# A hybrid encoder step on one core: activation and output buffers moved to 128 bytes past a multiple of 256

### What does this kernel compute?

```python
D_MODEL, SEQ, DEC_SEQ, DEPTH, D_FF = 1024, 512, 64, 2, 2816   # 512 + 64 = 576 tokens

def swiglu_ffn(h, g, w_in, w_out):
    gate, up = jnp.split(rmsnorm(h, g) @ w_in, 2, axis=-1)
    return (jax.nn.silu(gate) * up) @ w_out

for layer in range(DEPTH):                 # layer 0: retention; layer 1: forgetting attention (FoX)
    h = h + 0.5 * swiglu_ffn(h, ffn1_g[layer], ffn1_w_in[layer], ffn1_w_out[layer])
    h = h + mixer(rmsnorm(h, mix_g[layer]))          # its last product: o @ w_out
    h = h + 0.5 * swiglu_ffn(h, ffn2_g[layer], ffn2_w_in[layer], ffn2_w_out[layer])
    # after layer 0: keys, values and forget gates from rmsnorm(h, kv_g) @ w_kvf
```

### Which lines change?

Three lines move the place at which the next tiles of a region are put, each to the next byte that is 128 past a multiple of 256: all the tiles of `ffn`, the tiles of `ret` from `ogh` on, and the tiles of `fox` from `foxh` on. `ogh2`, which lies over `gT` from the region's middle, stays where it was.

```diff
         for region in ("ffn", "ret", "kv", "fox", "io"):
             place[region] = place["fixed"]
+        place["ffn"] += -place["ffn"] % 256 + 128
         acth = sb("ffn", "acth", [P, KMAX, T], F32R)
         actl = sb("ffn", "actl", [P, KMAX, T], F32R)
         place["tail"] = place["ffn"]
...
         sp_out = sb("ret_late", "sp_out", [P, 2, DV])
+        place["ret"] += -place["ret"] % 256 + 128
         place["ret_last"] = place["ret"]
         ogh = sb("ret", "ogh", [P, 4, T], F32R)
...
         pts = sb("fox", "pts", [P, 2, P])
+        place["fox"] += -place["fox"] % 256 + 128
         foxh = sb("fox", "foxh", [P, APART, T], F32R)
```

### Where does the old version spend its time?

One profiled execution on the slowest core, in us unless ns is written; L12 is line 12 of the kernel. 1 busy time (PEld: TensorE's weight loads), 2 busy tenths in 40 slices (PEclk: granted clock), 3 DMA queues, 4 the chain that ended last, 5 costly groups with the idle time before them and its releaser, 6 DMA issues.

```text
span 2559.5 us, 44070 instructions
## 1 busy us (share of the span) xinstructions
PE 2528.0 (99%) x18791; PEld 2458.5 (96%) x18791; DVE 1054.6 (41%) x1556; ACT 697.3 (27%) x994; POOL 338.6 (13%) x266
## 2 busy tenths in 40 slices
PE   8999999999999999999999999999999999999998
PEld 8999999989898989999999999999998789999998
DVE  4332334554545555332334343323335754332333
ACT  4221222121312232221222232212223542221221
POOL 0100113210111103100113211100121021100112
PEclk9999999999999999999999999999999999999999
DMA  5232232222223122232232442322324322232231
GB/s 151 82 103 62 83 95 83 83 79 67 87 67 94 55 71 85 88 106 59 82 95 72 140 113 82 98 75 75 91 82 117 114 76 79 82 107 58 83 96 48
DMA packets 394197, 221.71 MB, mean 87 GB/s; under 512 B 8592, under 2 KB 386544, under 8 KB 394064
## 3 DMA queue, kind: packets, MB, share of 16 engines
q1 hardware_dynamic: 389328, 205.22, 27.8%
q0 software_dynamic: 4544, 14.50, 1.7%
q10 hardware_dynamic: 192, 0.04, 0.0%
HBM read 206.01 MB, written 13.71 MB: 86 GB/s over the span
## 4 chain that ended last, share of the span: by engine, by line
PE 96%; DVE 2%; ACT 1%; DMA 0%; issue 0%; SPq 0%; POOL 0%; ACTq 0%; DVEq 0%; POOLq 0%
PE ps L1536 88%; PE ps L1914 1%; PE ps L1719 1%; PE ps L1705 1%; PE ps L1707 1%; PE ps L1706 1%; PE ps L1942 1%; PE ps L1966 1%; DVE wl L602 0%; PE ps L1819 0%; PE ps L1698 0%; DVE xl L917 0%; PE ps L1739 0%; ACT wh L597 0%; DMA xtok<-in_x_sample 0%; PE ps L1778 0%
## 5 line engine op out<-in xcount | busy, mean ns | idle before, releaser
L602 DVE TENSOR_TENSOR wl<-raw,wh 128x1024 fp32r<-128x1024 f32 (+3 forms) x352 | 446.6, 1269 | 1269.3 <-ACT wh L597 1268.9
L1536 PE MATMUL ps<-xh,wl 128*128 128x288 f32 x4000 | 861.0, 297 | 5.9 <-DVE xl L917 4.1
L1536 PE MATMUL ps<-xl,wh 128*128 128x288 f32 x4000 | 852.7, 295 | 0.0
L1536 PE MATMUL ps<-xh,wh 128*128 128x288 f32 x4000 | 852.6, 295 | 0.0
L597 ACT CAST wh<-raw 128x1024 fp32r<-128x1024 f32 (+3 forms) x352 | 375.8, 1068 | 1154.8 <-PE ps L1536 1153.6
L1536 PEld LDWEIGHTS ps<-xh,wl 128*128 128x128 f32 x4000 | 642.1, 189 | 11.9 <-DVE xl L917 4.8
L1536 PEld LDWEIGHTS ps<-xh,wh 128*128 128x128 f32 x4000 | 642.7, 189 | 0.0
L1536 PEld LDWEIGHTS ps<-xl,wh 128*128 128x128 f32 x4000 | 642.7, 189 | 0.0
L1536 PE MATMUL ps<-actl,wh 128*128 128x288 f32 x1408 | 301.1, 295 | 0.0
L1536 PE MATMUL ps<-acth,wl 128*128 128x288 f32 x1408 | 300.9, 295 | 0.0
L1536 PE MATMUL ps<-acth,wh 128*128 128x288 f32 x1408 | 299.0, 294 | 0.0
(11 more groups left out here) (247 smaller groups left out, 1641.6 us busy)
## 6 DMA issues: line engine op xcount, KB each, us to landing
raw<-in_ffn_w_in SPq DMA_DIRECT2D x176, 512.0 KB, 3.8
raw<-in_ffn_w_out SPq DMA_DIRECT2D x32, 768.0 KB, 4.8
raw<-in_ret_w_in SPq DMA_DIRECT2D x48, 512.0 KB, 3.9
raw<-in_ffn_w_out SPq DMA_DIRECT2D x32, 640.0 KB, 4.4
raw<-in_ret_w_out SPq DMA_DIRECT2D x32, 256.0 KB, 2.8
raw<-in_fox_w_kvf SPq DMA_DIRECT2D x16, 512.0 KB, 4.1
raw<-in_fox_w_q SPq DMA_DIRECT2D x8, 512.0 KB, 4.9
bias<-cum_scratch SPq DMA_DIRECT2D x16, 256.0 KB, 3.5
```

What stands on the lines that cost most here:

```text
L602: nc.vector.tensor_tensor(wl[:, s % SPLIT, 0:kt, :], raw[:, s, 0:kt, :], wh[:, s % SPLIT, 0:kt, :].bitcast(F32), ALU.subtract).then_inc(lo ...
L1536: mm = nc.tensor.matmul(out[:, a:z], w, x[:, a:z], start=start and n == 0, stop=stop and n == len(terms) - 1)
```

### How fast was the old version?

| | |
|---|---|
| median of 3 runs | 2562.39 us (2561.92 to 2563.28) |
| the profiled execution: time, span | 2561.19 us, 2559.5 us |
| granted TensorE clock, mean | 0.998 |
| busy: TensorE, weight loads, VectorE, ScalarE, GpSimd | 2528.0, 2458.5, 1054.6, 697.3, 338.6 us |
| chain that ended last | PE 96%, DVE 2%, ACT 1% |
| HBM read, written | 206.01 MB, 13.71 MB |

### What happened to the run time?

New time over old: 1.0045, so close to no change.

| | before | changed |
|---|---|---|
| median | 2562.50 us (2560.03 to 2566.15, 11 runs) | 2571.74 us (2569.59 to 2581.9, 11 runs) |
| ratio, 95% interval | | 1.0045 [1.0035, 1.0056] |
| the profiled execution: time, span | 2561.19, 2559.5 us | 2570.32, 2568.6 us |
| TensorE, VectorE, ScalarE busy | 2528.0, 1054.6, 697.3 us | 2537.0, 1054.6, 697.0 us |

The change makes the kernel slower by 9.2 us, 0.45%. Nearly all of it is TensorE's own time: its busy time rises by 9.0 us, and that of VectorE and ScalarE stands still.

A forecast was written before the change was run, and what follows sets the result against it. TensorE was taken to bound the kernel, busy 2528.0 of 2559.5 us. Dividing outputs between both cadences saved 0.6 ns x 5152 = 3.1 us, taken as some 2 us: forecast 2560 us, within 2550 to 2568.

The forecast's parts named there:

- TensorE bounds the kernel: Whole kernel: TensorE is busy for 2528.0 of the 2559.5 us, and the chain that ended last is 96% TensorE.
- the place alone doesn't set the cadence: FFN input parts: the same tile at the same address shows 133.1 ns in the first part, 130.0 in the second.
- can act only through the cadence of the products whose streamed operand it moves: FFN, retention and FoX products: no work moves; only the cadence of products with moved streamed operands can change.
- the sum over 5152 moved products: Moved FFN, retention and FoX products: all at 130.0 ns saves 11.8 us; all at 133.1 adds 4.1 us.
- output parts would divide into fast and slow as the input parts do: Output products: 24 units at 133.1 ns and 20 at 130.0, mean 131.7, saving 3.1 us over 5152 products.
- The way to the other side: Outputs fall into the slow cadence, 133.1 ns or a little more: 2567 to 2568 us; slower by over 0.2%, chance 0.18.

### Why was the prediction wrong?

The kernel took 2571.74 us, where 2560 was forecast, within 2550 to 2568. The main cause: with the FFN's output operands on a multiple of 128 bytes, TensorE no longer changes its pace (the time from one product's start to the next) between the parts of an FFN. A slow input part 0 (133.3 ns a product) is followed by a slow output part 0, a slow input part 1 and a slow output part 1. Before, with these operands 64 bytes past a multiple of 256, the output parts ran at 132.2 ns, and the input part behind them came out at the other pace, 130.0, in three of four FFNs. The three FFNs that are now slow throughout lose 4.40, 4.40 and 3.98 us; the one that is fast throughout gains 5.52.

- That TensorE bounds the kernel, and that the change acts through its pace, was right: its busy time rose by 9.0 us. The tiles that act are the FFN's two output operands: with everything else that the change moves moved, and these two left, the kernel took 2561.41 us, against 2562.45 unmoved.
- That the place alone doesn't set the cadence was right as well, and was read from one tile that showed 133.1 and 130.0 ns. What does set it was not asked. With six products that stream from 64 bytes past put ahead of each input part 1 of the changed kernel, that part ran at 130.0 ns in all four FFNs, with it the output part behind it in three, and the kernel took 2565.51 us; with the same six on multiples of 128 these parts stayed at 133.3, and it took 2582.79.
- The step that failed is that the change "can act only through the cadence of the products whose streamed operand it moves", and with it the sum over 5152 moved products. It put the input parts, whose tiles stay, at no change and gave no reason for it. In an FFN that starts slow, the two output parts lose 1056 x 1.1 ns = 1.2 us and the unmoved input part 1 loses 960 x 3.3 ns = 3.2 us; the chain of work that ended last shows 4.40 us. Nearly three quarters of the loss lay outside the sum. In the FFN that starts fast both terms have the other sign: 2.3 + 3.2 us gained, 5.52 in the chain.
- The estimate that output parts would divide into fast and slow as the input parts do, 131.7 ns on average, failed for the same reason: the second input part was fast in three FFNs because an output part at 64 past had gone before it. Take that away, and three FFNs of four are slow throughout.
- The way to the other side, all outputs at 133.1 ns and 2567 to 2568 us, had the outputs' pace nearly right in three FFNs and left out the input parts: 4.1 us against 9.2 measured. The four FFN stretches add up to 4.40 - 5.52 + 4.40 + 3.98 = 7.26 us. Of the rest, 1.5 us is a spell partly at half clock at the start of the fourth FFN. The change doesn't bring it about each time: with six products added to the changed kernel, in either place, the same 36 products took 4.97 and 4.98 us, as before, and not 6.51. Another 0.7 us went into TensorE's first products, and the FoX outputs gave back 0.6.
- The range was also too narrow for a time of two levels: 8 of 11 runs lie near 2571 us, 3 near 2581. The step fits a second FFN that starts fast or slow: it was fast in the changed kernel's trace, at the lower level, and slow in a trace of the kernel with the two operands moved alone, which took 2580.0 us.

The Trainium skill's page "TensorE: Matmul & The Clock Gate", section "Back-to-back issue gap", gives N / 2.4 + 2.5 ns for an isolated product; for 288 columns that is an estimate of 122.5. These products aren't isolated, each has its weight load beside it, and the traces show 130.0, 132.2 and 133.3 at a granted clock of 1.00; the measurement decides.

### What carries over to other kernels?

Where TensorE is never idle, take its pace section by section from the start times (first to last start over the count), not from mean durations: here 295 ns before and after hid 1 to 3 ns a product. If the same tile and code show two paces in one trace, find what ran just before each, and count the sections behind a change as well as those that it touches. Before moving an operand to "the better" address, price both paces: here the even pace of 132.2 ns, all products from 64 past, gave 2564.7 us, the mixture before gave 2562.5, and the address that can run at the faster pace of 130.0 gave 2571.7.

### What did the runs show of the hardware?

- Streams of 288 four-byte columns in halves that start 128 and 0 bytes past a multiple of 256 ran at 130.0 or at 133.3 ns a product, and in the changed kernel kept one of the two over whole FFNs, through 2,700 to 3,200 products, through loops and from section to section. In halves that start 64 and 192 past they ran at 132.2 whatever ran before. Behind each of the eight first output parts at that place, four in the kernel before and four in the run that moved everything but the FFN's output operands, the input part came out at the other pace than the input part ahead.
- Six products from 64 past were enough to change the pace from slow to fast in all four FFNs of the run that had them. In the last of these, five transposes later, it was slow again (130.0 ns ahead of them, 133.2 behind).
- What makes the start of an FFN slow or fast isn't settled. The second FFN started fast in the traces of the kernel before, of the changed one and of the run with all but the output operands moved, and slow in three other runs. Why a stream on a multiple of 128 has two paces stays open.
- At the start of the fourth FFN the chain runs over ScalarE and VectorE for 6.9 us in both traces, of which TensorE idles 1.1 us in the kernel before and 1.2 in the changed one. The granted clock behind was 1.00 (the level of 2.4 GHz) in the kernel before. In the changed one it was 0.74 over 6.5 us: products started every 240 ns at first, at the level of 1.2 GHz, and every 133 later, which cost 1.5 us. The other five traces have these products at 4.96 to 4.98 us, so pauses that are nearly alike were followed by either clock.
